# Branch attention with 128-row scores, zero-framed values, and wide scalings on GpSimd

**Profiler page.** How to read it: one execution, slowest core, us unless ns; L and a number is a source line. 1 busy time by engine, 2 the same in 40 slices (tenths; PEclk the granted TensorE clock), 3 DMA queues, 4 the chain that set the end, 5 groups by cost and what they waited for, 6 DMA issues and landing times.

```text
span 2842.2 us, 34266 instructions
## 1 busy us (share of the span) xinstructions
PE 2706.4 (95%) x12132; PEld 2146.5 (76%) x12132; DVE 1429.2 (50%) x2317; ACT 947.8 (33%) x1649; POOL 287.2 (10%) x268
## 2 busy tenths in 40 slices
PE   6989999999899999999989799899999999899999
PEld 5857888878655588888768677688887877688887
DVE  5885444334577554443343555544433665544422
ACT  4544332222355433232232533332322123333221
POOL 2002000010011020002300050200011050200000
PEclk9999999999699999999998999999999998999999
DMA  4202333223200033332322022133323233033322
GB/s 147 68 0 62 106 98 93 82 92 130 79 1 1 1 91 98 98 92 82 103 82 67 1 74 89 45 98 97 94 77 111 89 96 97 30 105 97 96 94 67
DMA packets 61359, 222.46 MB, mean 78 GB/s; under 512 B 7232, under 2 KB 7488, under 8 KB 60624
## 3 DMA queue, kind: packets, MB, share of 16 engines
q1 hardware_dynamic: 58896, 209.15, 23.9%
q0 software_dynamic: 2368, 12.06, 1.3%
HBM read 216.47 MB, written 2.10 MB: 77 GB/s over the span
## 4 chain that ended last, share of the span: by engine, by line
PE 87%; DVE 8%; ACT 2%; issue 1%; DMA 0%; DVEq 0%; ACTq 0%; POOL 0%; SPq 0%
PE psum L209 24%; PE psum L210 24%; PE psum L211 24%; PE psum L1814 3%; DVE conv_out L844 2%; PE psum L1776 1%; PE psum L1778 1%; PE psum L1795 1%; DVE wl L192 1%; PE psum L1207 1%; PE psum L1155 1%; ACT wh L186 1%; PE psum L1997 1%; PE psum L2601 1%; DVE xl L745 1%
## 5 line engine op out<-in xcount | busy, mean ns | idle before, releaser
L209 PE MATMUL psum<-xh,wh 128*128 128x512 f32 x1880 | 743.2, 395 | 49.6 <-DVE wl L192 23.3
L210 PE MATMUL psum<-xl,wh 128*128 128x512 f32 x1880 | 738.5, 393 | 0.0
L211 PE MATMUL psum<-xh,wl 128*128 128x512 f32 x1880 | 737.6, 392 | 0.0
L186 ACT ACTIVATE wh<-raw 128x1024 fp32r<-128x1024 f32 x404 | 421.0, 1055 | 794.1 <-PE psum L211 792.2
L192 DVE TENSOR_TENSOR wl<-raw,wh 128x1024 fp32r<-128x1024 f32 x404 | 533.0, 1332 | 262.3 <-ACT wh L186 262.3
L209 PEld LDWEIGHTS psum<-xh,wh 128*128 128x128 f32 x1880 | 356.6, 190 | 130.0 <-DVE xl L745 28.6
L211 PEld LDWEIGHTS psum<-xh,wl 128*128 128x128 f32 x1880 | 356.2, 189 | 76.4
L210 PEld LDWEIGHTS psum<-xl,wh 128*128 128x128 f32 x1880 | 356.5, 190 | 73.5
L209 PE MATMUL psum<-hidden_high,wh 128*128 128x512 f32 x704 | 279.2, 397 | 0.0
L210 PE MATMUL psum<-hidden_low,wh 128*128 128x512 f32 x704 | 279.0, 396 | 0.0
L211 PE MATMUL psum<-hidden_high,wl 128*128 128x512 f32 x704 | 279.0, 396 | 0.0
(11 more groups left out here) (411 smaller groups left out, 3350.7 us busy)
## 6 DMA issues: line engine op xcount, KB each, us to landing
raw<-ffn_in SPq DMA_DIRECT2D x176, 512.0 KB, 3.5
raw<-ffn_out SPq DMA_DIRECT2D x64, 448.0 KB, 4.2
raw<-ffn_out SPq DMA_DIRECT2D x32, 512.0 KB, 3.6
raw<-pw SPq DMA_DIRECT2D x24, 512.0 KB, 3.6
raw<-o_w_hgg SPq DMA_DIRECT2D x12, 512.0 KB, 4.1
raw<-w_q SPq DMA_DIRECT2D x8, 512.0 KB, 4.3
raw<-w_o SPq DMA_DIRECT2D x8, 512.0 KB, 3.5
raw<-e_w_qk SPq DMA_DIRECT2D x8, 512.0 KB, 3.6
```

What stands on the lines that cost most here:

```text
L186: self.nc.scalar.activation(self.wh[:, slot, :], self.raw[:, slot, :], ACT.Copy).then_inc(self.weights_high.sem, 1)
L209: nc.tensor.matmul(out, ah, bh, start=start, stop=False)
L210: nc.tensor.matmul(out, ah, bl, start=False, stop=False)
L211: return nc.tensor.matmul(out, al, bh, start=False, stop=stop)
```

**Timings so far.**

| what | value |
| --- | --- |
| time, median of three (lowest to highest) | 2844.07 us (2843.71 to 2844.92) |
| profiled execution: its time, its span | 2844.0 us, 2842.2 us |
| mean granted TensorE clock | 0.965 of 2.4 GHz |
| TensorE busy, whole span | 2706.4 us (95%) |
| VectorE, ScalarE, GpSimd busy, whole span | 1429.2, 947.8, 287.2 us |
| first score matmul of branch attention starts | 764.2 us |
| stretch 840 to 890 us (rounds): TensorE, VectorE, ScalarE, GpSimd busy | 50.00, 35.12, 25.07, 5.37 us |
| granted clock in that stretch; in 740 to 764 us and 764 to 790 us | 1.00; 0.50, 0.51 |

**Task.**

```python
slopes = 2.0 ** (-8.0 * (arange(N_HEADS) + 1) / N_HEADS)
...
s = einsum('bghqd,bgnd->bghqn', q_c, k_cmp) * scale          # compressed keys
s = where(valid, s - slopes * dist, NEG)
p_cmp = softmax(s) * valid.any(-1, keepdims=True)
o_cmp = einsum('bghqn,bgnd->bghqd', p_cmp, v_cmp)
...
s = einsum('bghqd,bgqkld->bghqkl', q_c, ks) * scale          # selected keys
p = softmax(where(dist >= 0, s - slopes * dist, NEG))
o_slc = einsum('bghqm,bgqmd->bghqd', p, vs)
...
s = einsum('bghqd,bgmd->bghqm', q_c, kw) * scale             # window keys
p = softmax(where(ok, s - slopes * dist, NEG))
o_win = einsum('bghqm,bgmd->bghqd', p, vw)
o = g_c[0] * o_cmp + g_c[1] * o_slc + g_c[2] * o_win
```

**Modification.** Queries: for each head the high part lies in its own 64 rows and the low part in the other 64. Keys: high parts in both halves of one tile, low parts in both halves of another. Each pair of score matmuls then has the same stationary queries, 128 rows, against the high and then the low keys; the product of both low parts, left out so far, is included. Values lie between two frames of 64 zero columns, so that a product with 128 columns puts a head into its own 64 rows of the sum and adds zeros to the others. The query is divided by the slope, the distance enters the maximum unscaled, and the maximum's instruction multiplies the sum by minus the slope; compressed keys are multiplied by the slope instead, one copy for each head. The slope multiplications of GpSimd and the four small copies ahead of the maxima go; GpSimd scales the probabilities of 512 and 384 columns, VectorE those of 128 and 256. The sets of probabilities go from four to three. The duplication of keys and queries by DMA goes, the keys are stacked after the compressed keys are made, and the turning of the values moves from the key and value projection to behind the compressed scores.

```diff
 # KeysValues: keys written to both halves by VectorE; values between zeros
-        self.values = c.arena("values", 68, [P, 2, NT, P])
+        self.values = c.arena("values", 60, [P, 2, NT, 2, 3 * HALF])
...
+    def keep(self, act, keys):
+        c = self.c
+        act.wait_ge(keys.done.sem, 4)
+        for b in range(2):
+            act.wait_ge(self.turned.sem, b + 1)
+            act.activation(self.values[:, b, :, :, HALF:2 * HALF],
+                           c.psum[:, 6 + b, :].rearrange("p (t g n) -> p t g n", t=NT, g=2),
+                           ACT.Copy).then_inc(self.copied.sem, 1)
+
+    def clear(self, pool, keys):
+        pool.wait_ge(keys.done.sem, 4)
+        for k in range(2):
+            pool.memset(self.values[:, :, :, :, 2 * HALF * k:2 * HALF * k + HALF].rearrange(
+                "p b t g n -> p (b t g) n"), 0.0).then_inc(self.cleared.sem, 1)
...
-                dve.tensor_tensor(self.keys[0:64, 2 * b, :], bank[0:64], c.rstd[0:64, :], ALU.mult).then_inc(
-                    self.written.sem, 1)
-                dve.tensor_tensor(self.keys[64:128, 2 * b + 1, :], bank[64:128], c.rstd[64:128, :],
-                                  ALU.mult).then_inc(c.banks_freed.sem, 1)
+                for g in range(2):
+                    own, other = slice(64 * g, 64 * g + 64), slice(64 - 64 * g, 128 - 64 * g)
+                    dve.tensor_tensor(self.keys[own, 2 * b + g, :], bank[own], c.rstd[own, :], ALU.mult).then_inc(
+                        self.written.sem, 1)
+                    dve.tensor_tensor(self.keys[other, 2 * b + g, :], bank[own], c.rstd[own, :], ALU.mult).then_inc(
+                        (c.banks_freed if g else self.written).sem, 1)
...
-            pool.dma_start(self.keys[64:128, 2 * b, :], self.keys[0:64, 2 * b, :]).then_inc(self.key_copies.sem, 16)
-            pool.dma_start(self.keys[0:64, 2 * b + 1, :], self.keys[64:128, 2 * b + 1, :]).then_inc(
-                self.key_copies.sem, 16)
...
 # StackQueries
-            dve.tensor_tensor(self.low[own], self.q[own], self.twice[h][own].bitcast(F32), ALU.subtract).then_inc(
-                self.low_done.sem, 1)
+            dve.tensor_tensor(self.stacked[h][other], self.q[own], self.stacked[h][own].bitcast(F32),
+                              ALU.subtract).then_inc(self.done.sem, 1)
...
-            pool.dma_start(self.twice[h][other], self.twice[h][own]).then_inc(self.copied.sem, 16)
...
 # StackKeys, now behind the compressed keys
-            dve.tensor_tensor(self.odd[0:64, k, :], keys[0:64], self.odd[0:64, k, :].bitcast(F32),
+            dve.tensor_tensor(self.parts[1][:, k, :], self.keys[:, k, :], self.parts[0][:, k, :].bitcast(F32),
                               ALU.subtract).then_inc(self.done.sem, 1)
-            dve.tensor_tensor(self.even[64:128, k, :], keys[64:128], self.odd[64:128, k, :].bitcast(F32),
-                              ALU.subtract).then_inc(self.done.sem, 1)
...
 # BranchAttention
-    ROUNDS, SETS, TURNED, RING, BIASES = 4 * KD, 4, 2, 8, 3
+    ROUNDS, SETS, TURNED, RING = 4 * KD, 3, 2, 8
...
     def gpsimd(self, pool):
...
         for n in range(self.ROUNDS):
-            if n >= 2 and self.head(n) != self.head(n - 1) and n % 4 >= 2 and self.head(n) + self.BIASES < HEADS:
-                self.slope(pool, self.head(n) + self.BIASES)
...
+            for i in (3, 2):
+                p = self.p[n % self.SETS][i]
+                pool.wait_ge(self.coef.sem, 2 * n + 2)
+                pool.tensor_scalar(p, p, self.stat(3, n)[:, i:i + 1], None, ALU.mult).then_inc(
+                    self.scaled_wide.sem, 1)
...
     def score(self, pe, n):
-        keys = (self.keys.even, self.keys.odd)[h][:, 2 * b + g, :]
+        high, low = (k[:, 2 * b + pair // 4, :] for k in self.keys.parts)
...
-            pe.matmul(out, self.stacked.twice[h][:, pair, t], keys[:, 0:width], start=True, stop=False,
-                      skip_group_check=True)
-            mm = pe.matmul(out, self.stacked.low[own, pair, t], keys[own, 0:width], start=False, stop=True,
-                           skip_group_check=True)
+            queries = self.stacked.stacked[h][:, pair, t]
+            pe.matmul(out, queries, high[:, 0:width], start=True, stop=False, skip_group_check=True)
+            mm = pe.matmul(out, queries, low[:, 0:width], start=False, stop=True, skip_group_check=True)
...
     def turn(self, pe, n):
-        pe.wait_ge(self.scaled.sem, 4 * n + 4)
+        pe.wait_ge(self.scaled_wide.sem, 2 * n + 2)
+        pe.wait_ge(self.scaled.sem, 2 * n + 2)
...
     def weigh(self, pe, n):
-            mm = pe.matmul(acc[own, t * P:S], self.kv.values[:, b, t, 64 * g:64 * g + 64], self.pt[n % self.TURNED][t],
-                           start=False, stop=(n % 4 >= 2 and t == self.LAID[-1]), skip_group_check=True)
+            mm = pe.matmul(acc[:, t * P:S], self.kv.values[:, b, t, g, window], self.pt[n % self.TURNED][t],
+                           start=False, stop=(n % 4 == 3 and t == self.LAID[-1]), skip_group_check=True)
...
     def vector(self, dve):
-                for i in self.ORDER:
+                for i in (0, 1):
                     p = self.p[n % self.SETS][i]
                     dve.tensor_scalar(p, p, self.stat(3, n)[:, i:i + 1], None, ALU.mult).then_inc(self.scaled.sem, 1)
...
     def bias_and_max(self, dve, n):
-            dve.tensor_copy(self.stat(4, n)[:, i:i + 1], self.c.eps[:])
-            dve.tensor_tensor_reduce(self.p[n % self.SETS][i], self.score_bank(i),
-                                     self.biases[head % self.BIASES][:, S - width:S], -1.0, BIG, ALU.add, ALU.min,
-                                     self.stat(0, n)[:, i:i + 1]).then_inc(self.scored.sem, 1)
+            dve.tensor_tensor_reduce(self.p[n % self.SETS][i], self.score_bank(i), self.distance[:, S - width:S], -slope,
+                                     BIG, ALU.add, ALU.min, self.stat(0, n)[:, i:i + 1]).then_inc(self.scored.sem, 1)
```

**Forecast.** The prediction took TensorE to bound the rounds, at 4.85 us of work and 4.95 us a round: 32 times 1.3 saves 42 us, the lead-in about 5 us more, giving 2797 us, between 2784 and 2824 us.

**Effect.** Change in run time: -1.7%.

| | time, median of four runs (lowest to highest) | ratio to before, 95% interval | span of the profiled execution |
| --- | --- | --- | --- |
| before | 2843.89 us (2843.71 to 2844.92) | | 2842.2 us |
| after | 2795.31 us (2794.53 to 2795.92) | 0.9828 (0.9811 to 0.9845) | 2794.1 us |

The changed kernel is 1.7% faster. The profiled execution of after falls into three parts by the start times in the trace: up to the first score matmul 759.4 us (before 764.2); from there to the first matmul of the output projection 174.3 us (before 222.1); the rest, whose code is the same, 1860.4 us (before 1855.9). The changes are -4.8, -47.8 and +4.5 us.

What follows compares the result with a forecast made beforehand.

Steps and rivals of the forecast that it cites:

- main step: In the score matmuls: both members 128 rows deep let weight loads overlap, eight times 0.18, 1.4 us a round.
- The products with the values: In the rounds' products with the values: framed values keep their streamed columns, so their 2.3 us stay.
- The round: In branch attention: TensorE's round falls from 6.26 to 4.85 us, taken as 4.95 us.
- The arrival: In each round: probabilities stand ready 6.2 us after its scores began, just when TensorE turns to them one round later.
- From rounds to total: Over the 32 rounds of branch attention: 1.3 us saved in each, 42 us together.
- The hand-over to GpSimd: In the rounds: GpSimd takes the scalings of 512 and 384 columns, 1.76 and some 1.3 us, together 3.1 us.
- strong mutual slowing: In the rounds: GpSimd and VectorE slow each other, scalings 6.4 us, a round about 6.6, 2850 us; slower had chance 0.04.
- The lead-in: Ahead of the rounds: stacking of keys, eight VectorE steps near 0.69 us, leaves the chain, about 5 us more saved.

**Why the prediction was right in its main step, and where its terms were off.**

**The main cause.** The scores alternated between matmuls of 128 and of 64 rows of the array, and ahead of each one TensorE's weight load (which puts the stationary operand into the array) stood exposed, about 0.2 us. The prediction said that matmuls all 128 rows deep would let the loads overlap and save 1.4 us a round. That step held: the trace shows the eight score matmuls at 1.39 us in place of 2.73, so 1.34 us saved. Making that one matmul 128 rows deep in the old kernel, and changing nothing else, took the time from 2845.1 to 2800.9 us, 44 us where the whole change gave 48.6, and the rounds from 222.1 to 180.2 us. Putting it back on 64 rows in the new kernel cost 39.8 us in the rounds (34.3 us in the total, as stages with the same code took 5.5 us less). No run has 64-row score matmuls alone, so whether the change of depth exposes the load, or 64 rows by themselves, is not separated.

The Trainium skill, in "TensorE: Matmul & The Clock Gate", Part 2, Step-by-step, says that weight loads are pulled ahead of running matmuls when the row groups don't conflict or the load goes to the background buffer. The trace agrees for a sequence of matmuls of one shape, also with the same 128 rows each time (loads 0.22 us apart for 512 columns); where matmuls of 64 and of 128 rows alternated it shows the load exposed (0.42 to 0.43 us from one load to the next).

**The products with the values.** The prediction said that the zero frames around the values change nothing, because the streamed columns are the same. That step failed. Without the frames TensorE changes between 64 and 128 columns twice a round, and the trace shows idle time ahead of the first weight load on both sides. The changed kernel's round averages 5.08 us without frames and 4.78 with them, and its rounds as a whole take 182.0 and 174.3 us. With the 64-row score matmul the step is the same size: 6.48 us unframed in the kernel before, 6.15 us framed. So the frames bring 7.7 us, which the whole program's times (2796.3 and 2795.3 us) hide behind differences in stages whose code is the same.

**The round.** The prediction said 4.95 us from 6.26: 4.85 us of work for TensorE, and GpSimd's scaling ready 6.2 us after the scores began, just as TensorE wants it. Its terms, 2.9 and 3.1 us, add to 6.0 and not to 6.2; the trace shows 5.99 us from the first score load (847.41 us) to GpSimd's end. The arrival held: GpSimd ends 0.05 us ahead of the transposes in three of four rounds, and in every second round the first transpose's load starts 0.24 to 0.26 us behind the last score load, against 0.14 us with all scalings on VectorE. What was off is the size of TensorE's own work: a round took 4.52 to 4.61 us, and 4.85 us, as predicted, without the frames. The frames made the difference.

**From rounds to total.** The prediction multiplied a saving of 1.3 us by 32 rounds, 42 us. The rounds fell from 222.1 to 174.3 us, 47.8 us: 1.70 us for each of 28 rounds on average, 47.6 us, and almost nothing in the first rounds, which fill the pipeline (28.7 us before, 27.8 us after), and in the last (11.9 and 12.6 us). Of the 47.8 us, 7.7 come from the frames, which the prediction had at nothing: without them the rounds fell by 40.1 us. In the first rounds the mean granted clock was low (0.66 from 758 to 790 us in the changed kernel, 1.00 from then on), and the first transposes waited 6.5 us for GpSimd.

**The hand-over to GpSimd.** The prediction took it as a relief for VectorE that costs nothing, with strong mutual slowing only as the way to end slower. It does cost: with all four scalings back on VectorE the kernel took 2785.9 us, 9.4 us less than the changed kernel's 2795.3. Of that, 4.7 us lie in the rounds (174.3 to 169.6 us), and 2.1 of these at full clock: 1.1 us over 28 rounds (4.78 and 4.74 us each) and 1.0 us in the last ones, where TensorE waited for GpSimd. The other 2.6 us lie in the first rounds, where the transposes waited 6.5 us for GpSimd and 3.8 us for VectorE, but where the granted clock differed too (0.64 and 0.71 in the 28 us from the first score matmul), so they are not shown to be the hand-over's alone. The remainder lies in stages with the same code and is not shown to come from the scalings. VectorE gains only 0.3 us a round by the hand-over, since its remaining scaling of 256 columns takes 0.78 us beside GpSimd and 0.35 us alone, and VectorE is not what bounds the round.

The Trainium skill, in "SBUF — State Buffer", Who interferes with whom, says that VectorE's tensor_scalar can take a mode in which it and GpSimd contend for a shared pair of ports, and that the later one is blocked until the earlier has ended. The trace agrees that the two contend: VectorE's 128-column scaling, which began ahead of GpSimd, kept its 0.29 us (845.66 against 845.72 us), and the 256-column one, which began behind it (845.86 us), more than doubled. It differs on the length: that scaling took 0.78 us and ended before GpSimd's instruction of 1.66 us had, as far as the profile's spans of GpSimd, which are rough, can tell.

**The lead-in.** The prediction gave 5 us for moving the keys' stacking off the chain ahead of the rounds. From the first matmul of the compression to the first score matmul it measured 36.0 us before and 32.4 us after, 3.7 us less by the unrounded times. The eight steps of the stacking, 5.7 us of VectorE, did leave. What the sum left out came in their place: VectorE now waits 1.7 us for GpSimd to clear the tile of compressed keys, which it does only when TensorE's compression has ended, and writes those keys in 1.23 us in place of 0.84. The chain of waits of the changed kernel shows it:

```profile
727.10 12.50 PE psum L1450 x256
739.71 0.52 POOL cmp_keys L1403
740.23 0.47 POOL cmp_values L1404
740.73 0.28 DVE cmp_keys L1426
```

**What it did not have.** The stages after the rounds, whose code is unchanged, took 1860.4 us in place of 1855.9, 4.5 us more. The largest piece lies between the output projection and the second block's first mixing product. Busy time of PE, PEld, DVE, ACT and POOL, then the mean granted clock, in that stretch, before and after:

```profile
986.30:1652.20 665.90, 633.48 (x2962) 523.46 (x2961) 298.76 (x434) 217.13 (x334) 60.72 (x51) 0.97 0.25 77
```

```profile
933.70:1602.50 668.80, 635.91 (x2963) 523.99 (x2961) 299.17 (x434) 217.14 (x334) 60.60 (x51) 0.96 0.25 76
```

The same instructions, 2.9 us more, and a slightly lower mean clock. Over all that follows the rounds, length times mean granted clock is 1799.0 us before and 1798.8 after (1855.9 at 0.9693, 1860.4 at 0.9669), and 1798.7 to 1800.1 us in all six kernels: the 4.5 us go with the clock. Why it was granted differently stays open. The total of 2795.3 us thus came so close to the 2797 us of the prediction because terms cancelled: about 6 us more in the rounds than said, 1.3 us less in the lead-in, 1.1 us gained ahead of it and 4.5 us given back behind the rounds, both where nothing was changed. That closeness is luck; the forecast of what the 128 rows bring is not.

**What to carry to other kernels.**

Look at the starts of the weight loads: where matmuls of different depth or width alternate and each load follows its predecessor by its own length plus the time that the columns take, give them one shape, by stacking terms or padding with zeros, before moving work between engines. Hand work to GpSimd only if the engine that loses it bounds the stage; here VectorE did not, and GpSimd's longer scalings ended only 0.05 us ahead of TensorE and held it up in every second round and at the end. Judge a change of a few us by the stage it touches, since stages with the same code differed here by up to 5.5 us between kernels, and look at their granted clock before looking for another reason.

**What the runs showed of the hardware that was not expected.**

A change of width from 128 to 64 columns exposed loads only at its borders, about 0.3 us a round in all, while alternating depth exposed one at every score matmul, 1.34 us a round. VectorE's scaling of 256 columns took 0.78 us beside GpSimd and 0.35 us alone, while its scaling of 128 columns stayed at 0.29 us and its copy out of PSUM at 0.68 us. Behind the rounds, where all kernels run the same code, the one with a mean granted clock of 0.9669 of 2.4 GHz took 1860.4 us, and the one with 0.9705 took 1854.9 us.
